# Gate, up and input weights stored by chunks, and a fourth place in two weight rings

### What does this kernel compute?

```python
x = x + 0.5 * swiglu(rmsnorm(x, ffn1_norm), ffn1_gate, ffn1_up, ffn1_down)
h = rmsnorm(x, mix_norm)
proj = h @ w_in                      # [diff q | diff k | diff v | dil q | dil k | dil v]
# A: 4 differential-attention heads, B: 8 dilated sliding-window heads
x = x + concat(A, B) @ w_out
x = x + 0.5 * swiglu(rmsnorm(x, ffn2_norm), ffn2_gate, ffn2_up, ffn2_down)
y = rmsnorm(x, final_norm)
# x: 16 x 2048 x 1024 f32; gate and up 1024 x 2816, down 2816 x 1024, w_in 1024 x 3072, all f32
# swiglu(x) = (silu(x @ gate) * (x @ up)) @ down
```

### What was edited?

Gate, up and input weights are stored in memory by chunks of 128 columns, so that what one partition reads for a chunk is 4 KB in a row; before it was 8 pieces of 512 B. The down weights stay as they were. The gate and up rings have four places, two of them new stretches of the shared buffer, and chunk 3 is asked for with the head, in the first FFN after x tile 7 has come.

```diff
--- before.py
+++ after.py
@@ -175,11 +175,11 @@
     x_in = din("x", [NSEQ, S, D])
     pos_in = din("positions", [NSEQ, S], I32)
     g_ffn1 = din("ffn1_norm", [1, D])
-    w1g = din("ffn1_gate", [D, DFF])
-    w1u = din("ffn1_up", [D, DFF])
+    w1g = din("ffn1_gate", [NCH, 128, D])
+    w1u = din("ffn1_up", [NCH, 128, D])
     w1d = din("ffn1_down", [DFF, D])
     g_mix = din("mix_norm", [1, D])
-    w_in = din("w_in", [D, 3072])
+    w_in = din("w_in", [24, 128, D])
     lq1 = din("lambda_q1", [1, 64])
     lk1 = din("lambda_k1", [1, 64])
     lq2 = din("lambda_q2", [1, 64])
@@ -187,15 +187,14 @@
     subln = din("subln_gain", [1, 128])
     w_out = din("w_out", [D, D])
     g_ffn2 = din("ffn2_norm", [1, D])
-    w2g = din("ffn2_gate", [D, DFF])
-    w2u = din("ffn2_up", [D, DFF])
+    w2g = din("ffn2_gate", [NCH, 128, D])
+    w2u = din("ffn2_up", [NCH, 128, D])
     w2d = din("ffn2_down", [DFF, D])
     g_fin = din("final_norm", [1, D])
     c_ident = din("c_ident", [128, 128], BF16)
     c_mask = din("c_mask", [128, 256], BF16)
     c_invf = din("c_invf", [128, 2], F32)
     y_out = nc.dram_tensor("y", [NSEQ, S, D], F32, kind="ExternalOutput").ap()
-    w_in_v = w_in.rearrange("(dc p) f -> p dc f", p=128)
     gains = (g_ffn1, g_mix, g_ffn2, g_fin)
     ffn_w = ((w1g, w1u, w1d), (w2g, w2u, w2d))
 
@@ -222,8 +221,8 @@
     rs4 = sb("rs4", [128, 2, 4], F32)
     U16 = sb("U16", [128, 52256], BF16)
 
-    wg_r = U16[:, 0:3072].rearrange("p (s c f) -> p s c f", s=3, c=8)
-    wu_r = U16[:, 3072:6144].rearrange("p (s c f) -> p s c f", s=3, c=8)
+    wg_r = [U16[:, a:a + 1024] for a in (0, 1024, 2048, 30752)]
+    wu_r = [U16[:, a:a + 1024] for a in (3072, 4096, 5120, 45088)]
     wd_r = U16[:, 6144:12288].rearrange("p (s f) -> p s f", s=6)
     aT = U16[:, 12320:28704].rearrange("p (s t) -> p s t", s=8)
     sg = U16[:, 28704:30752].bitcast(F32).rearrange("p (a b) -> p a b", a=2)
@@ -270,8 +269,8 @@
     d_ident, d_xt = sem("d_ident"), [sem(f"d_xt{i}") for i in range(3)]
     d_const, d_lam, d_gain, d_wout = sem("d_const"), sem("d_lam"), sem("d_gain"), sem("d_wout")
     d_x = [sem(f"d_x{t}") for t in range(NT)]
-    d_wg = [sem(f"d_wg{i}") for i in range(3)]
-    d_wu = [sem(f"d_wu{i}") for i in range(3)]
+    d_wg = [sem(f"d_wg{i}") for i in range(4)]
+    d_wu = [sem(f"d_wu{i}") for i in range(4)]
     d_wd = [sem(f"d_wd{i}") for i in range(6)]
     d_pos = sem("d_pos")
     d_win = [sem(f"d_win{i}") for i in range(6)]
@@ -442,15 +441,13 @@
 
 
     def pool_gate_up(e, f, c):
-        wg_v, wu_v = (w.rearrange("(dc p) f -> p dc f", p=128) for w in ffn_w[f % 2][0:2])
-        cs = slice(c * 128, (c + 1) * 128)
-        held = ring_before(f, c, 3)
+        held = ring_before(f, c, 4)
         if held:
             e.wait_ge(pe_gate, held[0] * NIT + FFN_POS[held[1], 3] + 1)
-        e.dma_start(out=wg_r[:, c % 3], in_=wg_v[:, :, cs]).then_inc(d_wg[c % 3], 16)
+        e.dma_start(out=wg_r[c % 4], in_=ffn_w[f % 2][0][c]).then_inc(d_wg[c % 4], 16)
         if held:
             e.wait_ge(pe_up, held[0] * NIT + FFN_POS[held[1], 3] + 1)
-        e.dma_start(out=wu_r[:, c % 3], in_=wu_v[:, :, cs]).then_inc(d_wu[c % 3], 16)
+        e.dma_start(out=wu_r[c % 4], in_=ffn_w[f % 2][1][c]).then_inc(d_wu[c % 4], 16)
 
     def pool_down(e, f, c):
         held = ring_before(f, c, 6)
@@ -462,26 +459,28 @@
         if f % 2:
 
             e.wait_ge(pe_av, VALUES[NS] * (f // 2 + 1))
-        for c in range(NHEAD):
+        for c in range(NHEAD if f == 0 else NHEAD + 1):
             pool_gate_up(e, f, c)
 
     def pool_ffn_body(e, f):
         if f == 0:
             e.wait_ge(d_x[7], 16)
+            pool_gate_up(e, f, NHEAD)
         for c in range(NHEAD):
             pool_down(e, f, c)
         for c in range(NHEAD, NCH):
-            pool_gate_up(e, f, c)
+            if c > NHEAD:
+                pool_gate_up(e, f, c)
             pool_down(e, f, c)
 
     def pool_win(e, s, u):
 
-        cols = (128 * u, 512 + 128 * u, 1024 + 128 * u) if u < 4 else tuple(1536 + 512 * k + 128 * (u - 4) for k in range(3))
+        cols = (u, 4 + u, 8 + u) if u < 4 else (8 + u, 12 + u, 16 + u)
         for k, col in enumerate(cols):
             n = 3 * u + k
             if u >= 2:
                 e.wait_ge(pe_u, item_made(s, u - 2, 4 * k + 3))
-            e.dma_start(out=win[:, n % 6], in_=w_in_v[:, :, col:col + 128]).then_inc(d_win[n % 6], 16)
+            e.dma_start(out=win[:, n % 6].rearrange("p c f -> p (c f)"), in_=w_in[col]).then_inc(d_win[n % 6], 16)
 
     def pool_scale(e, s, t):
 
@@ -552,17 +551,17 @@
         it = f * NIT + FFN_POS[c, tq]
         k = it % 2
         ts = slice(tq * 512, (tq + 1) * 512)
-        e.wait_ge(d_wg[c % 3], 16 * ring_round(f, c, 3))
+        e.wait_ge(d_wg[c % 4], 16 * ring_round(f, c, 4))
         if it >= 2:
             e.wait_ge(act_silu, it - 1)
         for dc in range(8):
-            ins = e.matmul(pb[k], lhsT=wg_r[:, c % 3, dc, :], rhs=hT[:, dc, ts], start=dc == 0, stop=dc == 7)
+            ins = e.matmul(pb[k], lhsT=wg_r[c % 4][:, dc * 128:(dc + 1) * 128], rhs=hT[:, dc, ts], start=dc == 0, stop=dc == 7)
         ins.then_inc(pe_gate, 1)
-        e.wait_ge(d_wu[c % 3], 16 * ring_round(f, c, 3))
+        e.wait_ge(d_wu[c % 4], 16 * ring_round(f, c, 4))
         if it >= 2:
             e.wait_ge(dve_aT, it - 1)
         for dc in range(8):
-            ins = e.matmul(pb[2 + k], lhsT=wu_r[:, c % 3, dc, :], rhs=hT[:, dc, ts], start=dc == 0, stop=dc == 7)
+            ins = e.matmul(pb[2 + k], lhsT=wu_r[c % 4][:, dc * 128:(dc + 1) * 128], rhs=hT[:, dc, ts], start=dc == 0, stop=dc == 7)
         ins.then_inc(pe_up, 1)
 
     def pe_y_block(e, f, g, b):
@@ -1302,6 +1301,9 @@
                 t = a[:, c0:c0 + 512].reshape(D, 4, 128)
                 a = np.concatenate([a[:, :c0], np.concatenate([t[:, :, 16:64], t[:, :, 0:16], t[:, :, 64:]], axis=2).reshape(D, 512),
                                     a[:, c0 + 512:]], axis=1)
+        if k in ("ffn1_gate", "ffn1_up", "ffn2_gate", "ffn2_up", "w_in"):
+
+            a = a.reshape(8, 128, -1, 128).transpose(2, 1, 0, 3).reshape(-1, 128, D)
         w[k] = np.ascontiguousarray(a)
     x = np.asarray(inputs["x"])
     pos = np.asarray(inputs["positions"]).astype(np.int32)
```

### What does the profiler show before the change?

One profiled execution on the slowest core, in us unless ns is written; L12 is line 12 of the kernel. 1 busy time (PEld: TensorE's weight loads), 2 busy tenths in 40 slices (PEclk: granted clock), 3 DMA queues, 4 the chain that ended last, 5 costly groups with the idle time before them and its releaser, 6 DMA issues.

```text
span 3022.6 us, 54473 instructions; the slowest of 8 cores (3011.6 to 3022.6 us)
## 1 busy us (share of the span) xinstructions
PE 2843.6 (94%) x19216; PEld 1427.8 (47%) x19216; DVE 1286.2 (43%) x2331; ACT 1093.7 (36%) x1726; POOL 289.7 (10%) x364
## 2 busy tenths in 40 slices
PE   4899999889999999999998999999889989999999
PEld 2444444555555444444443444445555454444444
DVE  2443344354443523444354543253544345433335
ACT  3111114577656621111370111166676555111114
POOL 0111010010100011111110011100111010111100
PEclk8899999999999999999998999999999999999999
DMA  7333332211234343323457333501223142333332
GB/s 160 46 43 40 38 34 30 57 23 26 47 60 110 47 67 35 42 32 41 69 177 171 40 39 42 56 29 33 29 29 61 57 104 27 40 42 43 43 36 112
DMA packets 296770, 170.47 MB, mean 56 GB/s; under 512 B 258240, under 2 KB 262464, under 8 KB 296512
## 3 DMA queue, kind: packets, MB, share of 16 engines
q0 software_dynamic: 247936, 86.00, 26.1%
q1 hardware_dynamic: 48576, 81.00, 8.4%
HBM read 215.19 MB, written 25.17 MB: 80 GB/s over the span
## 4 chain that ended last, share of the span: by engine, by line
PE 83%; DVE 5%; issue 4%; DMA 4%; ACT 3%; DVEq 0%; SPq 0%; POOL 0%; ACTq 0%; POOLq 0%
PE pall L559 20%; PE pall L565 19%; PE pall L580 19%; PE pall L630 7%; PE pall L768 4%; PE pall L689 4%; PE pall L635 3%; DMA U<-ffn_up 2%; PE pall L661 2%; PE pall L667 2%; PE pall L717 1%; PE pall L541 1%; ACT U L911 1%; DVE junk L1177 1%; DVE U L1182 1%
## 5 line engine op out<-in xcount | busy, mean ns | idle before, releaser
L879 ACT ACTIVATE U<-pall 128x512 f32<-128x512 f32 x352 | 210.5, 599 | 1417.1 <-PE pall L559 1416.9
L559 PE MATMUL pall<-hT,U 128*128 128x512 bf16 x2816 | 679.0, 385 | 21.1 <-DMA U<-ffn_gate 12.0
L565 PE MATMUL pall<-hT,U 128*128 128x512 bf16 x2816 | 673.1, 382 | 7.6 <-DMA U<-ffn_up 7.5
L1033 DVE TENSOR_TENSOR U<-U,pall 128x512 bf16<-128x512 f32 x352 | 241.9, 688 | 993.1 <-PE pall L565 953.3
L580 PE MATMUL pall<-U 128*128 128x512 bf16 x2816 | 619.0, 380 | 0.0
L1024 DVE SCALAR_TENSOR_TENSOR x_sb<-pall,x_sb 128x512 f32<-128x512 f32 x640 | 440.0, 691 | 119.1 <-DVE x_sb L1024 71.4
L911 ACT ACTIVATE U<-pall 128x1024 bf16<-128x1024 f32 (+1 forms) x472 | 422.8, 933 | 146.7 <-PE pall L667 76.9
L559 PEld LDWEIGHTS pall<-hT,U 128*128 128x128 bf16 x2816 | 277.7, 99 | 362.2 <-issue 38.4
L565 PEld LDWEIGHTS pall<-hT,U 128*128 128x128 bf16 x2816 | 277.3, 99 | 348.7 <-issue 22.9
L580 PEld LDWEIGHTS pall<-U 128*128 128x128 bf16 x2816 | 274.3, 98 | 323.9 <-issue 2.3
L1148 DVE TENSOR_TENSOR U<-U,maskb 128x1024 bf16<-128x1024 bf16 (+1 forms) x280 | 143.2, 515 | 280.7 <-ACT U L911 280.6
(11 more groups left out here) (82 smaller groups left out, 1691.3 us busy)
## 6 DMA issues: line engine op xcount, KB each, us to landing
U<-ffn_gate POOLq DMA_DIRECT2D x88, 256.0 KB, 4.4
U<-ffn_up POOLq DMA_DIRECT2D x88, 256.0 KB, 6.2
U<-ffn_down POOLq DMA_DIRECT2D x88, 256.0 KB, 6.5
x_sb<-x SPq DMA_DIRECT2D x32, 512.0 KB, 11.2
y<-U SPq DMA_DIRECT2D x32, 512.0 KB, 3.2
U<-w_in POOLq DMA_DIRECT2D x48, 256.0 KB, 6.2
U<-U SPq DMA_DIRECT2D x128, 64.0 KB, 2.0
x_sb<-v_turn SPq DMA_DIRECT2D x16, 512.0 KB, 4.7
```

What stands on the lines that cost most here:

```text
L559: ins = e.matmul(pb[k], lhsT=wg_r[:, c % 3, dc, :], rhs=hT[:, dc, ts], start=dc == 0, stop=dc == 7)
L565: ins = e.matmul(pb[2 + k], lhsT=wu_r[:, c % 3, dc, :], rhs=hT[:, dc, ts], start=dc == 0, stop=dc == 7)
L879: e.activation(out=sg[:, k, :], in_=pb[k], func=AF.Silu).then_inc(act_silu, 1)
L1033: e.tensor_tensor(out=aT[:, c % 8, tq * 512:(tq + 1) * 512], in0=sg[:, k, :], in1=pb[2 + k], op=ALU.mult).then_inc(dve_aT, 1)
```

### How fast was the old version?

| | |
|---|---|
| three timed runs | 3465.25, 3482.26, 3019.97 us; median 3465.25 |
| profiled execution | 3024.76 us, span 3022.6 us (8 cores: 3011.6 to 3022.6) |
| PE busy | 2843.6 us (94%) |
| DVE, ACT, POOL busy | 1286.2 (43%), 1093.7 (36%), 289.7 us (10%) |
| granted TensorE clock, mean | 0.980 to 0.982 of full speed on every core |
| DMA packets | 296,770, of them 258,240 under 512 B |
| gate, up, down transfers | 88 each, median 4.4, 6.2, 6.5 us from issue to landing |
| w_in transfers | 48, median 6.2 us |

### Did it help?

The edit hardly moved the run time (-0.25%).

Over 22 runs each the changed kernel took 3018.51 us (median) and the kernel before 3025.55 us; the ratio is 0.9975, with a 95% interval of 0.9968 to 0.9982. By the ratio that is 7.6 us off 3025.55, where 29 were forecast. (Executions in which the cores of one die held a lower clock, such as one of 3342.11 us with 0.864 to 0.871 on cores 4 to 7, are in the medians and left out of every ratio here.)

What follows compares the result with a forecast made beforehand. TensorE was taken to bound the kernel, so sooner packets pay only at its weight waits and at the start. 11 + 18 = 29 us off 3024.8 gave 2996, with 2983 to 3022 by like runs and a range reaching to 3475.

Steps and rivals of the forecast that it cites:

- 11 at the start: Start: x tiles 4 to 7 begin 9 to 12 us sooner, some 2 us wait for up weights remains; gain 11 us.
- 18 at the third FFN: Third FFN's head: 16 us from fetching chunk 3 earlier through the fourth place, plus 2 us for matmuls at lower clock.
- within 2%: Whole kernel, runs at the same level: time within 2% of the kernel before, chance 0.91.
- this window's wait for weights: Third FFN's head: chunk 3 can be asked for only when slot 0 falls free; TensorE waits 12.0 + 4.2 us.
- Chunk 3 is fetched with the head, before TensorE needs it: Third FFN's head: the fourth place lets chunk 3 come early, worth 16 us.
- way to a slower kernel: Mixers: larger packets delay rope moves and x tiles, 16 units each lose about 1.5 us, start gains nothing; near 3031 us.
- The 2 us for the lower clock after the pause: Third FFN's head: matmuls running at the lower clock after TensorE's pause, gain 2 us.
- TensorE's 13.8 us wait: Start: TensorE's longest wait, for normalized rows made of x tiles 4 to 7; most of it was to go.
- 4 KB packets were put at 201 ns: Weight queue: 4 KB packets scaled from the other queue's 84 ns for 1.67 KB.
- The 51 ns for the small ones: Weight queue before: 12,600 us over 247,936 packets, so 51 ns each.
- my difference: Start, six weight transfers: 19.6 us of the 16 engines with small packets, 9.6 us with an eighth as many.
- like runs: Whole kernel: expected 2983 to 3022 us by like runs; slower runs on another level stretch the range to 3475.

### Why was the prediction right on the sign and wrong on the size?

The forecast was 29 us, to 2996: 11 at the start, 18 at the third FFN (the first of the second sequence). The direction and "within 2%" held; the gain was 7.6 us, a quarter of it. By the medians of eight cores in the two profiled executions 4.4 us came at the start and 4.7 at the third FFN (9 of the 11 by which those executions' cores differ; the timed ones differ by less).

**The main cause: the weights' larger packets took the DMA engines from the stores of y.** When the third FFN starts, the first sequence's y is stored and the second's x loaded, and the DMA engines are full. The prediction named this window's wait for weights (16 us on the slowest core, correctly) and its cure by the fourth place (correctly). With the fourth place alone, in the old layout, the stretch from the third FFN's first gate matmul to chunk 4's fell from 105.2 to 89.3 us, 15.9 of the 18 that I gave it, and the kernel took 3014.59 us, ratio 0.9951 (0.9931 to 0.9971). With the 4 KB layout added the stretch is 100.5 us. The transfers for chunks 4 to 6, not needed for another 30 us or more, then landed after 15 us instead of 42, and the y stores after 15.3 us instead of 12.9. VectorE stood at its wait for a staging place, ahead of the products that TensorE needed, and TensorE waited for VectorE 11.1 us there (median of eight cores), 4.6 with the fourth place alone. With these weight transfers (eight of 256 KB, two of them down weights) held back until the last y tile was written, and no byte left out, the wait was 2.4 us, the stretch 88.1 us, and the kernel took 3006.04 us, ratio 0.9919 (0.9894 to 0.9944). That run shows that the transfers' place in time, not the total of bytes, cost the gain.

**How the packets do it.** While weights were in flight beside the stores, the two queues got the same number of packets through. Queues on the slowest cores (packets, MB, share of 16 engines), before, from 1584 to 1596 us:

```profile
q1 hardware_dynamic: 966, 3.52, 84.1%
q0 software_dynamic: 968, 0.24, 23.9%
```

and in the changed kernel, from 1580 to 1598 us:

```profile
q0 software_dynamic: 792, 1.44, 52.7%
q1 hardware_dynamic: 789, 2.86, 50.9%
```

So one weight packet went for each packet of stores and loads, whatever its length; it held an engine 47 ns before (0.239 x 192 us / 968) and 192 ns after (0.527 x 288 us / 792), and the stores and loads fell from 81 packets a us to 44 (966 in 12 us, 789 in 18). The Trainium skill, "DMA: Bandwidth & Descriptors", section "Queues, rings and completion order", says that an engine takes turns between queues by whole packets. The equal counts agree with it; how many of the profile's packets make one turn they do not show.

**The failed step at the third FFN** is a term that the sum left out: it took 18 us for the fourth place and put what larger packets do to the y stores there at nothing. The fourth place alone brought 15.9 us; the layout on top of it cost 11.2 (89.3 to 100.5). "Chunk 3 is fetched with the head, before TensorE needs it" was true (no wait for gate or up weights was left on any core), but I did not ask what would end last once the weights did not. The answer was in the trace before: VectorE already waited 6.8 us for y stores there, hidden by TensorE's own pause. The prediction's way to a slower kernel did name bunched traffic from larger packets, but looked for it in the mixer, where nothing moved (909 us from the first FFN's chunk 4 to the second FFN in both kernels), and not where the engines were full. The 2 us for the lower clock after the pause were rather too few: the three passes behind it on the slowest core, begun at a granted clock of 0.50, took 3.57, 3.57 and 2.69 us where others take 1.89, 4.2 us more.

**At the start** the prediction said that x tiles 4 to 7 would be asked for 9 to 12 us sooner, and that most of TensorE's 13.8 us wait would go. They were asked for 6.6 us sooner (median 29.8 to 23.2 us), and the wait did go: on the slowest core it was 13.8 us and is 4.2, as a median 12.2 and 4.9. The failed step is that the sum took this wait for the gain and left the work ahead of it where it was. The same packets made x tiles 1 to 3 late (from 6 to 12 us the queue of the x loads moved 1.44 MB before and 0.63 MB in the changed kernel, on the slowest cores). The first gate matmul went from 21.1 to 26.0 us, with the new layout alone to 26.3, and ScalarE squares tiles 4 to 7 only after the silu that follows it. So the second quarter began 4.2 us sooner and not 11. Besides, I read the prize off the slowest core: its second quarter began at 51.75 us, while the median of eight was 47.6. With tiles 4 to 7 asked for some 10 us sooner still, it did not move (44.2 us against 43.4). With the weights of chunks 1 and 2 held until x tile 3 was there, it began at 41 to 42 us on four cores and at 47 to 48 on the four others, so the start is close to balanced between two bounds; what divides the cores was not found.

**The estimate of packets** was good in one part: 4 KB packets were put at 201 ns, and the changed kernel's weight packets took 199 on average in the 40 us from 1560. There was some luck in it, for the 201 were scaled from a mean over packets of all sizes in the other queue. The 51 ns for the small ones was a mean over both kinds in the queue; in the same 40 us of the kernel before they took 45, so the engine time saved was smaller than the 10 us of my difference.

**The rest** went as said: the input projection did not wait for weights before or after, and TensorE's busy time is 2843 us in both. The result, 3018.51, lies inside the 2983 to 3022 that I gave for like runs; the point of 2996 does not fit the measured 7.6 us.

### What carries over to other kernels?

When a wait for a transfer is removed in a window where the DMA engines are full, find which engine waits for the other transfers of that window, even if it is hidden now, and expect it to end last next. In this kernel the layout with longer packets made its queue faster at the cost of the other one (stores and loads fell from 81 packets a us to 44): use such a layout where the data are waited for, and hold back what is not needed yet. Read a prize off the median of the cores, not off the slowest one alone, and when a wait shrinks, look whether the work ahead of it came later.

### What did the runs show of the hardware?

Two DMA queues with work shared full engines packet for packet, 968 to 966 with weight packets that wrote 256 B and 792 to 789 with 2 KB ones, so a queue's share of the engines went with the length of its packets (24% and 53%). It was not so everywhere: from 6 to 12 us of the kernel before the counts were 702 and 398, and why was not looked into.

The gain of two edits was far from their sum: 15.9 us for the fourth place and -1.1 for the layout over the stretch in the third FFN, 4.7 together. Cutting seven eighths of the x loads (stretch 87.7 us) and holding back eight weight transfers with no byte less (88.1 us) brought the same. And four of the eight cores saw x tile 3 some 2 us sooner than the others at the start (squared at 19.3 to 19.5 us on cores 0, 3, 4 and 7 of the changed kernel, at 21.4 to 21.9 on the rest), though all ran the same program.
